# The second layer's first norm moved into the stage that sums the experts' rows, and its modulation formed in the first layer's window attention

### What does this kernel compute?

```python
for l in range(DEPTH):                       # DEPTH = 2
    sh1, sc1, g1, sh2, sc2, g2 = split(silu_c @ w_ada[l] + b_ada[l], 6)      # and the same from silu_cc
    h = rmsnorm(x, norm1[l]) * (1.0 + sc1) + sh1
    p = h @ w_in[l]
    ...                                      # hyena, window, neighbourhood, gated delta: y
    x = x + g1 * (y @ w_out[l])
    h2 = rmsnorm(x, norm2[l]) * (1.0 + sc2) + sh2
    x = x + g2 * moe_ffn(h2, ...)            # TOP_K = 4 rows a token, weighted, summed
return rmsnorm(x, norm_f)
```

### Which lines change?

`stage_norm` is gone. `stage_moe_out` of the first layer norms each tile as soon as it is summed, from the copy in SBUF: square, root and scaling on ScalarE, transposes on TensorE, gain and shift as before. The second layer's modulation, with its 12 loads, 12 products, turns and stores, is now made in the window projection of the first layer, one product behind each group, with three places for the loads. `modT`, `gain` and `mod_rows` exist once for each layer. The final stage keeps its work, in the new order.

```diff
 class Modulation:
+        if part == 0 and self.rows_banks[j] in self.rows_banks[:j]:
+            pe.wait_ge(self.row_ready, j)
...
 def stage_window(nc, g, l, ctx):
+        mod = Modulation(nc, g, l + 1, st, st.sb("ada", [P, 3, 2, Modulation.WIDE]), (6, 6, 6)) if l + 1 < DEPTH else None
             def rotate(pe, n, copied):
+                if mod and n >= 1:
+                    mod.product(pe, n - 1)
+                    if n in (5, 9):
+                        mod.turn(pe, n // 4 - 1)
+                    if n == 11:
+                        mod.product(pe, 11)
+                        mod.turn(pe, 2)
             def combine(dve, n):
+                if mod and n == 0:
+                    nc.vector.memset(mod.bias[:], 0.0).then_inc(mod.bias_cleared, 1)
+                if mod and n in (4, 8):
+                    mod.add_bias(dve, n // 4 - 1)
+                if mod and n in (6, 10):
+                    mod.scales(dve, n // 4 - 1)
...
+                if mod and n == 10:
+                    mod.add_bias(dve, 2)
+                    mod.scales(dve, 2)
             def load(sp, first_loaded, rest_loaded):
+                if mod:
+                    for i in range(mod.places):
+                        mod.load(sp, i)
+                    mod.load_small(sp)
+                    for i in range(mod.places, mod.LOADS):
+                        mod.load(sp, i)
+                    mod.store(sp)
...
 def stage_moe_out(nc, g, l, tiles, final):
-        mod = None if final else Modulation(nc, g, l + 1, st, g.hT[:]...)
...
                 for t in range(tiles):
                     wait(sp, x_stored[t % 3], 16 * (t // 3))
+                    if not final:
+                        wait(sp, scaled, t - 2)
                     sp.dma_start(x[:, t % 3], g.x_dram[t * P:(t + 1) * P, :]).then_inc(x_loaded[t % 3], 16)
...
+                def turn(t):                                   # TensorE
+                    pe.wait_ge(scaled, t + 1)
+                    wait(pe, taken_lo, t - 1)
+                    wait(pe, taken_hi, t - 1)
+                    for k in range(KD):
+                        mm = nc.tensor.transpose(g.ps[:, 4 + 2 * (t % 2) + k // 4, ...], xn[:, t % 2, k * P:(k + 1) * P], g.ident[:])
...
                     nc.vector.tensor_tensor(x[:, t % 3], x[:, t % 3], tmp[:, t % 2], ALU.add).then_inc(summed, 1)
-                    if final and t:
-                        norm(t - 1)
+                    if t:
+                        scale_out(t - 1)                       # mean, and the reciprocal of ScalarE's root
+                        if not final and t >= 2:
+                            take(t - 2)                        # gain and shift of features 0 to 511
+                scale_out(tiles - 1)
+                if not final:
+                    take(tiles - 2)
+                    take(tiles - 1)
...
                 for t in range(tiles):                         # ScalarE
                     act.wait_ge(summed, t + 1)
+                    if not final:
+                        act.dma_start(g.x_dram[t * P:(t + 1) * P, :], x[:, t % 3]).then_inc(x_stored[t % 3], 16)
+                    wait(act, squared, t)
+                    nc.scalar.activation(sq[:], x[:, t % 3], ACT.Square, accum_out=ss[:, t:t + 1]).then_inc(squared, 1)
+                    act.wait_ge(mean_ready, t + 1)
+                    nc.scalar.activation(rs[:, t:t + 1], ss[:, t:t + 1], ACT.Sqrt).then_inc(root_ready, 1)
+                    put(t)                                     # xn = x * 1/root
+                    if not final and t >= 1:
+                        take(t - 1)                            # gain and shift of features 512 to 1023
...
-            else:
-                stage_norm(nc, g, l, latent, context)
```

More of the change, by code:

```diff
@@ L117, with __init__ @@
     WIDE = TILES * BANK
-    ROWS_BANK, TURN_BANK = 4, 7
-    def __init__(self, nc, g, l, st, w):
+    TURN_BANK = 7
+    def __init__(self, nc, g, l, st, w, rows_banks=(4, 5, 6)):
+        self.rows_banks = rows_banks
         self.nc, self.g, self.l, self.w, self.places = nc, g, l, w, w.shape[1]
@@ L153, in store @@
         for c in range(self.TILES):
-            to = self.g.mod_rows.rearrange("s (j c n) -> s c j n", j=self.GROUPS, c=self.TILES)
+            to = self.g.mod_rows_of[self.l].rearrange("s (j c n) -> s c j n", j=self.GROUPS, c=self.TILES)
             sp.dma_start(to[:, c], self.rows[32 * c:32 * c + 2]).then_inc(self.rows_stored, 16)
@@ L161, in product @@
         pe.wait_ge(self.w_loaded[i % self.places], 16 * (i // self.places + 1))
+        if part == 0 and self.rows_banks[j] in self.rows_banks[:j]:
+            pe.wait_ge(self.row_ready, j)
         for kk in range(2):
             for c in range(self.TILES):
-                mm = nc.tensor.matmul(g.ps[32 * c:32 * c + 32, self.ROWS_BANK + j, :], g.siluT[:, 2 * part + kk, :],
+                mm = nc.tensor.matmul(g.ps[32 * c:32 * c + 32, self.rows_banks[j], :], g.siluT[:, 2 * part + kk, :],
                                       self.w[:, i % self.places, kk, c * BANK:(c + 1) * BANK],
@@ L179, in add_bias @@
         dve.wait_ge(self.part_done, (j + 1) * self.PARTS)
-        self.nc.vector.tensor_tensor(self.rows[:, j], self.g.ps[:, self.ROWS_BANK + j, :], self.bias[:, j], ALU.add).then_inc(self.row_ready, 1)
+        self.nc.vector.tensor_tensor(self.rows[:, j], self.g.ps[:, self.rows_banks[j], :], self.bias[:, j], ALU.add).then_inc(self.row_ready, 1)
     def scales(self, dve, j):
@@ L185, in scales @@
         turned = g.ps[:, self.TURN_BANK, :].rearrange("p (i c s) -> p c i s", i=4, c=self.TILES)[:, :, :, 0:2]
-        nc.vector.tensor_copy(g.modT[:, 16 * j:16 * j + 16, :].rearrange("p (c i) s -> p c i s", i=4), turned).then_inc(self.cols_ready, 1)
+        nc.vector.tensor_copy(g.modT_of[self.l][:, 16 * j:16 * j + 16, :].rearrange("p (c i) s -> p c i s", i=4), turned).then_inc(self.cols_ready, 1)
         dve.wait_ge(self.norm_loaded, 32)
@@ L191, in scales @@
                 nc.vector.scalar_tensor_tensor(
-                    out=g.gain[:, i], in0=g.modT[:, sc0:sc0 + KD, :], scalar=1.0,
+                    out=g.gain_of[self.l][:, i], in0=g.modT_of[self.l][:, sc0:sc0 + KD, :], scalar=1.0,
                     in1=self.normT[:, i, :].unsqueeze(2).to_broadcast([P, KD, 2]), op0=ALU.add, op1=ALU.mult).then_inc(self.scales_ready, 1)
@@ L333, in _ @@
                 m.turn(pe, 2)
[L336 to L406, removed]
@@ L2579, in stage_moe_out @@
         ye = st.sb("ye", [P, 6, D])
+        sq = st.sb("sq", [P, D])
+        xn = st.sb("xn", [P, 2, D])
         ss = st.sb("ss", [P, tiles])
-        mod = None if final else Modulation(nc, g, l + 1, st, g.hT[:].rearrange("p k n -> p (k n)")[:, 0:4 * Modulation.WIDE].rearrange(
-            "p (i k n) -> p i k n", i=2, k=2))
+        rs = st.sb("rs", [P, tiles])
+        rt = st.sb("rt", [P, tiles])
         y_landed = [st.sem(f"y_landed{i}") for i in range(6)]
-        added = st.sem("added")
-        names = "gb_loaded gated summed squared mean_ready root_ready rstd_ready normed out_ready".split()
-        gb_loaded, gated, summed, squared, mean_ready, root_ready, rstd_ready, normed, out_ready = (st.sem(n) for n in names)
+        names = "gb_loaded added combined gated summed squared mean_ready root_ready rstd_ready out_ready scaled turned step taken_lo taken_hi weights_ready sums_ready".split()
+        (gb_loaded, added, combined, gated, summed, squared, mean_ready, root_ready, rstd_ready, out_ready, scaled, turned, step, taken_lo,
+         taken_hi, weights_ready, sums_ready) = (st.sem(n) for n in names)
         x_loaded = [st.sem(f"x_loaded{i}") for i in range(3)]
@@ L2594, in _ @@
                     sp.dma_start(gb[:, s], g.mod_rows[s:s + 1, 5 * D:6 * D].to_broadcast([P, D])).then_inc(gb_loaded, 16)
[L2595 to L2603, removed]
-                if mod:
-                    sp.wait_ge(gb_loaded, 48)
-                    mod.store(sp)
-            if mod:
-                @block.tensor
-                def _(pe):
-                    for i in range(mod.LOADS):
-                        mod.product(pe, i)
-                    for j in range(mod.GROUPS):
-                        mod.turn(pe, j)
+                if final:
+                    sp.dma_start(nf[:], g.norm_f.rearrange("(o n) -> o n", o=1).to_broadcast([P, D])).then_inc(gb_loaded, 16)
+                for t in range(tiles):
+                    wait(sp, x_stored[t % 3], 16 * (t // 3))
+                    if not final:
+                        wait(sp, scaled, t - 2)
+                    sp.dma_start(x[:, t % 3], g.x_dram[t * P:(t + 1) * P, :]).then_inc(x_loaded[t % 3], 16)
             @block.gpsimd
             def _(pool):
-                if mod:
-                    mod.clear(pool)
                 rows = g.y_dram[0:blocks_of(tiles)].rearrange("b p n -> (b p) n")
@@ L2623, in _, with scale_out @@
```

(90 more changed lines are left out.)

### Where does the old version spend its time?

The page is one execution under the profiler, slowest core; times in us unless marked ns, Lnnn a source line. Parts: engine busy times, 40 slices in busy tenths (PEclk is TensorE's granted clock), DMA queues, the critical chain, the costliest instruction groups (busy, mean ns, idle before and its releaser), DMA issues. The chain is left out here.

```text
span 4548.8 us, 75681 instructions
## 1 busy us (share of the span) xinstructions
PE 3910.2 (86%) x29708; PEld 2386.2 (52%) x29709; DVE 1835.8 (40%) x3852; ACT 753.8 (17%) x1612; POOL 526.9 (12%) x588
## 2 busy tenths in 40 slices
PE   5989899978889899999825998989888798999991
PEld 2446566667764444444402447675677643444440
DVE  3343335456656311111155234153666563111116
ACT  2102213211112111111102003041211111111111
POOL 0000000011123311111130000000111033100003
PEclk8999999989999999999956899999899899999995
DMA  8100101040012356776295011001100123777836
GB/s 315 55 20 13 38 1 38 10 187 1 1 68 99 120 194 256 285 257 256 89 414 213 9 32 36 3 11 37 38 4 4 35 102 133 270 257 267 303 144 249
DMA packets 169948, 553.17 MB, mean 122 GB/s; under 512 B 43760, under 2 KB 74888, under 8 KB 137898
## 3 DMA queue, kind: packets, MB, share of 16 engines
q1 hardware_dynamic: 121322, 381.77, 23.2%
q0 software_dynamic: 27936, 93.38, 5.7%
q10 hardware_dynamic: 20448, 74.46, 4.0%
HBM read 448.68 MB, written 100.87 MB: 121 GB/s over the span
## 5 line engine op out<-in xcount | busy, mean ns | idle before, releaser
L2490 PE MATMUL ps<-wgu_ex,hT 128*128 x1696 | 754.2, 598 | 11.7 <-issue 8.9
L2490 PEld LDWEIGHTS ps<-wgu_ex,hT 128*128 128x128 f32 x1696 | 318.6, 193 | 372.4 <-issue 372.4
L1599 PE MATMUL ps<-hT 64*64 64x64 f32 x10240 | 389.3, 232 | 64.8 <-DVE hT L1829 31.6
L1599 PEld LDWEIGHTS ps<-hT 64*64 64x64 f32 x10240 | 362.8, 146 | 86.5 <-issue 79.1
L2470 PE MATMUL ps<-wd_ex,hidT_moe 128*128 x848 | 381.7, 593 | 2.1 <-DVE hidT_moe L2564 2.1
L2558 DVE TENSOR_TENSOR hid_moe<-sg_moe,ps 128x256 f32<-128x256 f32 x106 | 44.7, 421 | 700.6 <-ACT sg_moe L2528 700.6
L2012 PE MATMUL ps<-w_out_gm,mixed 128*128 128x512 f32 x576 | 254.7, 601 | 1.8 <-ACT mixed L2085 1.8
L2470 PEld LDWEIGHTS ps<-wd_ex,hidT_moe 128*128 128x128 f32 x848 | 153.4, 191 | 155.3 <-issue 155.3
L1286 PE MATMUL ps<-hT,w_gd 128*128 128x512 f32 (+1 forms) x576 | 217.3, 539 | 10.3 <-DMA w_gd<-in_w_in 10.3
L521 PE MATMUL ps<-hT,w_hy 128*128 128x512 f32 (+1 forms) x480 | 196.8, 572 | 0.5 <-DMA w_hy<-in_w_in 0.5
L2550 DVE COPY y_moe<-ps 128x512 f32<-128x512 f32 x106 | 73.3, 692 | 302.5 <-PE ps L2470 302.5
(11 more groups left out here) (409 smaller groups left out, 5715.9 us busy)
## 6 DMA issues: line engine op xcount, KB each, us to landing
wgu_ex<-in_moe_gate SPq DMA_DIRECT2D x64, 1024.0 KB, 8.2
wgu_ex<-in_moe_up SPq DMA_DIRECT2D x64, 1024.0 KB, 10.7
wd_ex<-in_moe_down SPq DMA_DIRECT2D x64, 1024.0 KB, 12.7
y_dram<-y_moe ACTq DMA_DIRECT2D x106, 512.0 KB, 8.8
w_front<-in_w_ada SPq DMA_DIRECT2D x12, 2048.0 KB, 7.5
hT<-in_w_ada SPq DMA_DIRECT2D x12, 2048.0 KB, 16.9
y_dram<-zero_gd SPq DMA_DIRECT2D x32, 512.0 KB, 14.8
x_dram<-x_mix ACTq DMA_DIRECT2D x18, 512.0 KB, 2.6
```

The source lines that it names most:

```text
L1599: mm = nc.tensor.matmul(ps[RS[c], 2 * d + place[0], col:col + C], lhs(d, h, c), rhs(d, h, c), start=True, stop=True)
L2490: mm = nc.tensor.matmul(g.ps[:, 2 + q, :], xT[:, q, k, :], wgu[:, bass.ds(place, 1), :, k, :].rearrange("p o i n -> p (o i) n"), start=k = ...
```

### How fast was the old version?

| what | before |
|---|---|
| time, median of 3 (lowest to highest) | 4538.9 us (4536.61 to 4542.33) |
| profiled execution: time, span | 4550.57 us, 4548.8 us |
| busy: PE, DVE, ACT, POOL | 86%, 40%, 17%, 12% |
| DMA, mean over the span | 122 GB/s |
| 2262 to 2423 us (sum of experts' rows, first layer): busy PE, DVE, POOL; DMA share and rate; granted clock | 45.19, 78.19, 49.31 us; 0.92, 366 GB/s; 0.60 |
| 2423 to 2462 us (norm): busy PE, DVE, ACT; DMA share; granted clock | 18.56, 23.80, 28.28 us; 0.40; 0.54 |
| 0 to 120 us (front stage, which also makes 12 products of `w_ada`): DMA rate | 321 GB/s |
| 340 to 380 us (window projection, first layer): busy PE, DVE; DMA share; granted clock | 40.00, 5.88 us; 0.13; 0.97 |
| 380 to 420 us (the same and the start of its attention) | 36.29, 11.59 us; 0.00; 1.00 |
| 4460 to 4549 us (sum and final norm, second layer): busy DVE, ACT, POOL; DMA share and rate | 72.28, 12.10, 33.22 us; 0.78, 285 GB/s |
| norm: one gain or shift of half a tile on VectorE (L391, L394) | 0.69 us |
| final norm: the scaling of a tile on VectorE (L2633) | 1.28 us |
| from the first store of the modulation rows (L155, 2418.67 us) to the norm stage's first load (2423.94 us) | 5.27 us |

### What did the forecast say?

It took DMA, shared by gathers and loads, to bound the old sum, VectorE the new one and TensorE the window projection. Saving 79 us and paying 51 us gave 28 us less, 4511 us, range 4496 to 4527 us.

### Did it help?

Faster: a run takes 1.0% less time than it did.

The changed kernel takes 4493.67 us (median of 4 runs, 4489.65 to 4499.85) against 4540.61 us (4 runs, 4536.61 to 4545.72) for the kernel before on the same chip: ratio 0.9897, 95% interval 0.988 to 0.9914. That is 47 us less, between 39 and 54.

What follows compares the result with a forecast made beforehand.

Steps and rivals of the forecast that it cites:

- The gathers share the queues with those loads: First layer's sum: expert-row gathers compete with the modulation's 2 MB loads, DMA 92% busy, ten tiles taking 148 us.
- the stage without them takes 117 us in all, 79 us less: First layer's sum and norm, joined and without the `w_ada` loads: 117 us, 79 us less than the 196 us before.
- 9.6 us a tile: Joined sum and norm: last stage's 9.5 us, minus 1.28 us scaling, plus gain and shift of 0.69 us each; ten tiles 96 us.
- the tail: End of the joined sum and norm: the last tile's root, transposes and gain take about 7 us.
- VectorE is the new limit: Joined sum and norm: resembles the program's last stage, a tile every 9.5 us with VectorE as its limit.
- Twelve products of 3.6 us lengthen it by 43 us.: Window projection, TensorE busy without a gap: twelve modulation products at 3.6 us each add 43 us.
- Three turns 2 to 3 us, the stores at the end 5 us.: Window projection: three turns add 2 to 3 us, and the row stores at its end hold the barrier for 5 us.
- The loads hide behind the projection.: Window projection: DMA nearly idle, 25 MB at 321 GB/s take 78 us, under the projection's new 120 us, so loads mostly hide.
- The strongest way to the other side: Summing stage: gathers' round trip through VectorE and GpSimd sets 14 us a tile; 41 us saved, 51 paid, 4549 us; no own chance.

### Why was the prediction right about the way and wrong about the size?

The forecast was 4511 us, 28 us less; measured were 4493.67 us, 47 us less than 4540.61. **The main cause of the gain is that 25.2 MB of modulation weights no longer pass through a stage that was limited by DMA.** With them the first layer's summing stage moved 58.86 MB, most of them at 406 to 427 GB/s, and took 158 us; with the modulation moved away and nothing else changed in it, it moved 33 MB and took 93.7 us, and the kernel 4505.91 us. Joining the norm to it gave 20 us more by the stages and 12 us by the medians, and the window stage paid 31 us back.

- *"The gathers share the queues with those loads"; the stage without them takes 117 us in all, 79 us less.* Right, and the size nearly: it took 112.0 us, 84.0 us less. The changed kernel with the twelve loads put back into that stage as mere traffic, read by nothing, needed 155.7 us for it and 4532 us in all, against 4494 us without them and 4540 us before. Of the terms, 9.6 us a tile was 9.49; but the first two tiles have no gain and shift to do yet and the first lost 1.7 us to its gathers and not 4, so that the adding was over 91.6 us after the first rows and not 100, and the tail took 10.4 us and not 7.
- *VectorE is the new limit, a tile at the pace of the program's last stage.* Right: 9.49 us, and 9.50 us there. With the modulation moved and the norm left out of the stage a tile took 7.67 us; VectorE set that pace too, with DMA at 413 GB/s, the rate at which it had limited the old stage (406 to 427).
- *"Twelve products of 3.6 us lengthen it by 43 us."* **This is the step that failed.** A product took 1.92 us in the window projection, and its followers start 1.85 us behind it: 12 times 1.85 are 22 us. The 3.64 us had been read from the summing stage, where TensorE stood idle for 5 to 11 us ahead of each product (30 ahead of the first); the one read ran at a granted clock of 0.50, that is 1.2 GHz. In the window projection TensorE works without a gap, at a granted clock of 0.98 on average, and the products ran at 1.00, that is 2.4 GHz. With small products that nothing reads put ahead of each product of the old stage, ten of the twelve products there took 1.92 us, at a granted clock of 1.00, and making every product twice in the new place cost 20.5 us, not 43. The page "TensorE: Matmul & The Clock Gate" of the Trainium skill, section "What's actually happening", says that an idle array is clocked at 1.2 GHz and a busy one at 2.4 GHz; the trace agrees with both levels, by the 3.64 and 1.92 us of one and the same work.
- *Three turns 2 to 3 us, the stores at the end 5 us.* Near enough. Of the 30.8 us that the stage grew, 24.8 are TensorE's stretch (22 of products, the rest turns and small gaps), 3.9 the end of the projection, which waits for the stores (5.4 us from the last product to the attention's first work, 1.4 before), and 2 us lie ahead and behind.
- *The loads hide behind the projection.* Right: a 2 MB load landed 8.6 us after its issue with three places, and TensorE was busy for all of the 101.2 us from its first matmul there to its last product.
- *The strongest way to the other side: a pace of 14 us a tile that comes from the gathers' round trip.* Refuted by the kernel in which the modulation alone was moved: with the same gathers and the same waits for them a tile took 7.67 us.

With 22 in place of 43 us the same sum gives 28 + 21 = 49 us less, against 47 by the medians and 53 by the stages of the two profiled executions. The 4 us between 49 and 53 are the other misses: sum and norm saved 5 us more than forecast, and the window stage grew by 1 us more. They are no larger than the 4.5 us by which the rest of the kernel differed between those executions.

The mistake could be avoided from the trace of before alone. Its front stage makes the same products: one at 19.46 us took 1.92 us at a granted clock of 1.00, and one at 70.48 us 3.64 us at 0.50.

### What carries over to other kernels?

A TensorE duration is worth only as much as the clock it was read at: when work moves from a stage that waits for data into one that keeps TensorE busy, price it from rows at the clock of the place where it goes, here half the time. Ask of a stage with full DMA how many of its bytes it needs: 25 MB of weights that only had to be there later, with their products, cost 64 us in a stage limited by DMA (44 us as bytes alone, with the norm joined) and no wait of TensorE beside 100 us of matmuls, where only the products cost time. A join that saves a stage of 38 us but adds 1.8 us to the limiting engine for each of ten tiles is worth the difference, 20 us by the stages. Beside the loads, where that engine had idle time, the same join would have saved some 34 us, by an estimate from these runs, so two savings in one stage cannot be priced apart from each other.

### What did the runs show of the hardware that was not expected?

- This core, the only one that the program uses, held 406 to 434 GB/s for 120 us and more, in the kernel before and in the one with the loads put back, with reads of weights, gathers and stores mixed. The page "DMA: Bandwidth & Descriptors" of the Trainium skill, section "Where 436 GB/s comes from", puts the ceiling of the ports at 435 GB/s and names about 358 GB/s, the rate of an HBM stack halved for its two cores, as what binds transfers between HBM and SBUF; the first agrees with these traces, the second does not hold for this core, and the measurement decides.
- With 2 MB loads beside it at that load, a 512 KB gather landed after 17.2 to 17.7 us at the median of the stage, and after 6.2 us where DMA ran at 291 GB/s without them. A full DMA alone does not make the difference: with the 2 MB loads gone and the norm not joined, DMA still moved 413 GB/s in the steady part and the gathers there landed after 6.5 us. Where on their way the other 11 us were spent, no run shows.
- With small products that nothing reads put ahead of each product of the summing stage, TensorE ran one product after 14.75 us of idleness at the low clock (0.51) in 3.57 us, and the next, behind 8 us of the small ones, at the high clock (1.00) in 1.92 us, while DMA moved 422 GB/s beside it: full DMA alone did not hold the clock down.
